# Four weight pairs of the second expert wait for the second block's rows

### Which function is being tuned?

```python
def moe_ffn(x2, router_w, router_bias, w_exp_gate, w_exp_up, w_exp_down):
    n_tok, d = x2.shape
    n_asg = n_tok * TOP_K
    expert_idx, gates = route(x2, router_w, router_bias)
    flat_e = expert_idx.reshape(-1)
    order = jnp.argsort(flat_e)
    sorted_e = flat_e[order]
    tok = order // TOP_K
    counts = jnp.bincount(flat_e, length=N_EXPERTS)
    padded = (counts + MOE_BLOCK - 1) // MOE_BLOCK * MOE_BLOCK
    ...
    buf = jnp.zeros((n_blocks * MOE_BLOCK, d), x2.dtype).at[dest].set(x2[tok])
    ...
    def expert_block(args):
        xb, e = args
        hb = jax.nn.silu(xb @ w_exp_gate[e]) * (xb @ w_exp_up[e])
        return hb @ w_exp_down[e]

    yb = lax.map(expert_block, (buf.reshape(n_blocks, MOE_BLOCK, d), block_expert))
    y_sorted = yb.reshape(n_blocks * MOE_BLOCK, d)[dest]
    g_sorted = gates.reshape(-1)[order].astype(x2.dtype)
    return jax.ops.segment_sum(y_sorted * g_sorted[:, None], tok, num_segments=n_tok)
```

### What does the change do?

A new semaphore, `dealt`, is raised by GpSimd once in each layer, after the second block's rows have landed in `xg`. SyncE waits for it before it issues pair 2 of the second expert, so that pairs 2 to 5 of that expert, and all loads that follow in SyncE's order, come after it. Pairs 0 and 1 (`RA // 2` is 2) go out as before. GpSimd itself now waits for the rows before it goes on to the loop over the blocks.

```diff
@@ SyncE, per layer
                     for t in range(PAIRS):
                         sp.wait_ge(w_lo[2 * t], N_EXP * ly + 2)
                         sp.wait_ge(w_lo[2 * t + 1], N_EXP * ly + 2)
+                        if t == RA // 2:
+                            sp.wait_ge(*due("dealt", 1))
                         land(1, [t])
@@ GpSimd, per layer
                     pool.wait_ge(scat, 16 * 2 * TT * (ly + 1))
                     pool.dma_start(xg[:, :], xbuf[1]).then_inc(xg_in, 16)
+                    pool.wait_ge(xg_in, xg_goal)
+                    pool.sem_inc(S["dealt"], 1)
```

More of the change, by code:

```diff
@@ L231, in build @@
             sc nm ex pn ptr pte pv mla opd vd stdd lnx lng lnb lnp x1d x1e lg sgd used_d pfx nbd
-            rwd lbm lbd cntd chain_d mixs_l mixs_m nz lnm lnm_p chosen scd rowsd c4d xal
+            dealt rwd lbm lbd cntd chain_d mixs_l mixs_m nz lnm lnm_p chosen scd rowsd c4d xal
             xbt hbt sgs hbd xbh xbh2 xbl htt hth htl yevd allst
@@ L247, in build @@
                    sc=HEADS * TT, nm=HEADS * TT, ex=HEADS * TT, pn=HEADS * TT, ptr=HEADS * TT, pte=HEADS * TT, pv=HEADS, mla=HEADS, opd=2 + TT,
-                   vd=2 * TT, stdd=2 * TT, lnx=2 * TT, lng=2 * TT, lnb=TT + 1, lnp=TT - 1, lnm=TT + 1, rwd=1, lbm=1, lbd=1, cntd=1, lnm_p=TT - 1, x1d=TT, x1e=TT, lg=TT, sgd=TT,
+                   vd=2 * TT, stdd=2 * TT, lnx=2 * TT, lng=2 * TT, lnb=TT + 1, lnp=TT - 1, lnm=TT + 1, dealt=1, rwd=1, lbm=1, lbd=1, cntd=1, lnm_p=TT - 1, x1d=TT, x1e=TT, lg=TT, sgd=TT,
                    used_d=1, pfx=1, nbd=1, mixs_l=1, mixs_m=1, chosen=1, scd=1, rowsd=1, c4d=1, xal=TT, allst=1, sp_abs=1, sp_exp=1, pad=1)
```

### What does the profiler show before the change?

The page is one execution under the profiler, slowest core; times in us unless marked ns, Lnnn a source line. Parts: engine busy times, 40 slices in busy tenths (PEclk is TensorE's granted clock), DMA queues, the critical chain, the costliest instruction groups (busy, mean ns, idle before and its releaser), DMA issues.

```text
span 1270.8 us, 17557 instructions
## 1 busy us (share of the span) xinstructions
PE 1108.7 (87%) x5264; PEld 899.2 (71%) x5265; DVE 936.5 (74%) x1204; ACT 814.1 (64%) x1055; POOL 149.3 (12%) x142
## 2 busy tenths in 40 slices
PE   7999989993999999996189999899939999999940
PEld 6877666883888888885078776568828888888840
DVE  5367574787799999995753674847868999999737
ACT  4225654363899999994232366543639999999821
POOL 0200011021000000001812000010300000000026
PEclk9999999997999999999589999999969999999985
DMA  9932111159799999976412221212589999999643
GB/s 367 363 119 75 46 67 67 67 186 394 272 369 385 404 392 394 393 284 234 168 67 86 72 75 34 66 67 95 225 348 336 368 393 392 396 405 393 260 128 134
DMA packets 55191, 298.14 MB, mean 235 GB/s; under 512 B 6896, under 2 KB 7152, under 8 KB 30064
## 3 DMA queue, kind: packets, MB, share of 16 engines
q1 hardware_dynamic: 44208, 259.36, 53.3%
q0 software_dynamic: 10944, 38.28, 8.4%
HBM read 263.54 MB, written 34.08 MB: 234 GB/s over the span
## 4 chain that ended last, share of the span: by engine, by line
PE 78%; DVE 10%; issue 4%; DMA 3%; ACT 2%; POOL 2%; POOLq 0%; ACTq 0%; DVEq 0%; SPq 0%
PE bank L379 22%; PE bank L381 22%; PE bank L380 22%; PE bank L603 2%; DVE x L1354 2%; POOL xbuf L1418 2%; PE bank L489 1%; DMA xg<-xbuf 1%; PE bank L565 1%; PE bank L647 1%; DMA yg<-xbuf,small 1%; PE bank L480 1%; PE bank L481 1%; DVE xc L1107 1%; PE bank L532 1%
## 5 line engine op out<-in xcount | busy, mean ns | idle before, releaser
L1280 DVE TENSOR_TENSOR lo_b<-raw_b,hi_b 128x1024 fp32r<-128x1024 f32 x240 | 280.7, 1221 | 34.1 <-ACT hi_b L885 33.6
L885 ACT ACTIVATE hi_b<-raw_b 128x1024 fp32r<-128x1024 f32 x240 | 238.3, 1056 | 8.3 <-DMA raw_b<-we_in 4.5
L1280 DVE TENSOR_TENSOR lo_a<-raw_a,hi_a 128x1024 fp32r<-128x1024 f32 x120 | 139.5, 1221 | 7.4 <-ACT hi_a L885 7.0
L695 ACT ACTIVATE hi_a<-raw_a 128x1024 fp32r<-128x1024 f32 (+1 forms) x62 | 61.6, 999 | 110.3 <-PE bank L381 110.3
L885 ACT ACTIVATE hi_a<-raw_a 128x1024 fp32r<-128x1024 f32 x120 | 118.1, 1050 | 13.1 <-DMA raw_a<-we_in 8.7
L379 PE MATMUL bank<-xt_hi,hi_a 128*128 128x512 f32 x272 | 108.1, 398 | 2.9 <-DVE xt_lo L970 2.9
L379 PE MATMUL bank<-hi_a,xb_hi 128*128 128x512 f32 x256 | 104.5, 408 | 3.9 <-DVE xb_lo L1286 3.9
L380 PE MATMUL bank<-xt_lo,hi_a 128*128 128x512 f32 x272 | 106.8, 393 | 0.0
L381 PE MATMUL bank<-xt_hi,lo_a 128*128 128x512 f32 x272 | 106.8, 393 | 0.0
L379 PE MATMUL bank<-hi_b,ht_hi 128*128 128x512 f32 x256 | 102.5, 400 | 1.7 <-ACT yb L899 1.7
L380 PE MATMUL bank<-lo_a,xb_hi 128*128 128x512 f32 x256 | 101.6, 397 | 0.0
(11 more groups left out here) (254 smaller groups left out, 2353.0 us busy)
## 6 DMA issues: line engine op xcount, KB each, us to landing
raw_b<-we_in SPq DMA_DIRECT2D x128, 1024.0 KB, 7.7
raw_a<-we_in SPq DMA_DIRECT2D x64, 1024.0 KB, 8.1
raw_a<-wm_in SPq DMA_DIRECT2D x54, 512.0 KB, 4.3
xbuf<-cst SPq DMA_DIRECT2D x25, 512.0 KB, 7.2
xbuf<-yb POOLq DMA_DIRECT2D x17, 384.0 KB, 6.9
raw_a<-wm_in SPq DMA_DIRECT2D x16, 384.0 KB, 2.9
xg<-xbuf POOLq DMA_DIRECT2D x16, 384.0 KB, 8.5
lnbc<-ln_in SPq DMA_DIRECT2D x4, 1024.0 KB, 7.7
```

The costliest lines, as they stand in the source:

```text
L695: nc.scalar.activation(hi(n % RA)[:, 0:w], raw(n % RA)[:, 0:w], ACT.Copy).then_inc(S["a_hi"], 1)
L885: nc.scalar.activation(hi(j), raw(j), ACT.Copy).then_inc(w_hi[j], 1)
L1280: nc.vector.tensor_tensor(lo(j), raw(j), f(hi(j)), ALU.subtract).then_inc(w_lo[j], 1)
```

### What were the times without the change?

| | before |
|---|---|
| median of 3 runs | 1270.16 us (1269.12 to 1275.17) |
| the profiled execution's own time | 1272.32 us |
| its span in the trace | 1270.8 us |
| TensorE matmul busy | 1108.7 us, 87% |
| VectorE busy | 936.5 us, 74% |
| ScalarE busy | 814.1 us, 64% |
| mean granted TensorE clock | 0.944 |
| HBM read, written | 263.54 MB, 34.08 MB |

### Did it help?

Faster: a run takes 0.57% less time than it did.

| | before | with the change |
|---|---|---|
| median of 9 runs each | 1275.17 us (1269.12 to 1279.78) | 1265.61 us (1262.82 to 1269.59) |
| profiled execution, its own time | 1272.32 us | 1268.17 us |
| its span | 1270.8 us | 1266.6 us |
| mean granted TensorE clock | 0.944 | 0.943 |

The ratio is 0.9943, with a 95% interval of 0.992 to 0.9966: faster by 0.57%, or 7.3 us of 1275. The two medians stand 9.6 us apart, which is inside that interval. The forecast was 12.6 us.

What follows compares the result with a forecast made beforehand. TensorE was taken to bound the kernel nearly everywhere (87% busy), but at the change it waits for the second block's rows. Saving 6.3 us per layer, 12.6 in both, takes 1270.2 to 1257.6, say 1258 us, range 1249 to 1267.

Steps and rivals of the forecast that it cites:

- a start 6.3 us sooner in each layer: Second expert's first products: predicted near 312 instead of 318.4, a gain of 6.3 us per layer, 12.6 us in both.
- TensorE's 20 us wait for the rows: First layer, after the first expert's products: TensorE stands still from about 295 until 315.00, when the rows have landed.
- a scatter bound by its own descriptors: Scatter, rival: rows still land at 315, start slips to about 326, giving 1285 us; chance of over 0.5% slower 0.09.
- 4.2 MB at 0.42 MB per us, 10 us of shorter scatter: Scatter of the second block's rows: 4.2 MB of weights taken out of its way, ending it near 297 instead of 306.9.
- The rows' fetch on an empty queue, 4 us against 8: Load of the rows into `xg` after the scatter: estimated 4 us instead of 8 under load, landing near 301.
- Late pairs 2 and 3 take 11 us between the landing of the rows and the start: Second expert's held weights: leave at 301, land near 305.5 and 308; splits and evictions add 4 us, start near 312.
- The third expert's weights land by about 316: Loads behind the hold: pairs 4 and 5 and the third expert's weights arrive before TensorE needs them, keeping the gain.
- Both layers alike, and the stretches between unchanged: Whole kernel: the 6.3 us gain counted once in each layer, 12.6 us in both, and taken whole off 1270.2.

### Why was the prediction right about the way and wrong about the size?

The main cause of the measured gain: with four weight pairs held back, 2.1 MB instead of 6.3 MB of weights run beside the 4.2 MB scatter, TensorE turns the second block's rows 12.1 us sooner, and after the wait for the late pairs the second expert's products start 4.2 us sooner, 36.5 us after the first scatter instead of 40.7. At the end of the first layer 4.0 us of that are left, and 3.0 us at the end of the second (315.8 us from its first scatter to its last eviction before, 312.8 after). The sum, 7.0 us, agrees with the measured 7.3 us (ratio 0.9943, interval 0.992 to 0.9966). The forecast was a start 6.3 us sooner in each layer (318.4 less 312, which is 6.4), kept whole to the end.

- **What bounds the kernel there.** The prediction took TensorE's 20 us wait for the rows, released by scatter and fetch, as the place of the gain. Right: that wait fell to 7.9 us. Without any weights beside the scatter the rows were asked for 16.3 us after its first issue, with two pairs 21.6 us, with four 26.5 us, with no hold 29.2 us. The rival, a scatter bound by its own descriptors, would have left 29.2 unchanged.
- **The step that failed: 4.2 MB at 0.42 MB per us, 10 us of shorter scatter.** It saved 7.6 us (29.2 to 21.6; the four other kernels that let the same two pairs go first asked for the rows at 20.4 to 21.5), and the rows landed at 303.2, not 301. The forecast counted all weights that moved before the rows were asked for as standing ahead of the scatter. Holding back pairs 4 and 5 alone saved 2.7 us, holding back pairs 2 and 3 as well 4.9 us more: only pairs 2 and 3 cost the scatter what the forecast had for each 2.1 MB, 5 us. The queues of the kernel before show that from 302 to 306.92 nearly only weights moved (packets, MB, share):

```profile
q1 hardware_dynamic: 275, 2.05, 98.8%
q0 software_dynamic: 24, 0.05, 2.8%
```

  The 2.05 MB of weights lay in the scatter's tail, a wait of 4.9 us for its last 0.05 MB and its completion. With the change the tail is still 2.2 us, from 297.4 to 299.56, with hardly a byte in it:

```profile
q0 software_dynamic: 17, 0.04, 4.8%
```

  So taking the weights out of the tail saved 2.7 us and not 4.9. The Trainium skill, "DMA: Bandwidth & Descriptors", section "Anatomy of one DMA — SWDGE (gpsimd) path", puts the fixed part of a transfer, mostly the wait for the write's receipt, at about 2.0 us. The tail's 2.2 us is of that size, but in this trace the last packets still passed at 298.7, and only 0.9 us came after them.
- **The rows' fetch on an empty queue, 4 us against 8.** Right: 3.6 us. By the Trainium skill, same page and section (2.0 us and the bytes at 436 GB/s), the 0.5 MB would take 3.2 us, an estimate; the trace's 3.6 decides.
- **Late pairs 2 and 3 take 11 us between the landing of the rows and the start.** Right: 11.3 us (303.16 to 314.50), with ScalarE waiting 9.8 us for pair 2. With only pairs 4 and 5 held, the start came 3.4 us behind the rows and 2.9 us earlier than with the change.
- **The third expert's weights land by about 316, before TensorE needs them, so the gain reaches the end.** Wrong on the landing, and this caps the gain: ScalarE waited for the third expert's first pair until 319.6. At the change's own start this cost little (pair 0 four us sooner moved the first layer's end 0.5 us forward and the second's 0.5 us back), but an earlier start is not kept whole. With only pairs 4 and 5 held, the second expert started 7.1 us sooner than before the change, more than the forecast's 6.3, and that kernel too gained only 8.5 us (0.9933) and not 12.6: ScalarE waited 8.2 us for the third expert's first pair, and 5.7 us reached the end of the first layer, 4.4 us that of the second. With all four pairs held and the rows evicted ahead of the late pairs, the start was 6.5 us sooner than with the change, and the layer ended where it did with the change; TensorE waited 2.8 us for `hb` at the next turn and went on at the low clock. With the third expert's pairs moved forward in the queue as well, the layer ended 3.9 us sooner. The hold stops all weights that follow in SyncE's order: the weight queue stood empty from the end of pair 1, about 294, until 303.2, and the 5.2 MB up to the third expert's first pair then took 16.4 us.
- **Both layers alike, and the stretches between unchanged.** This was taken for granted, and it is off by 2.8 us in the profiled pair. The first layer's scatter was issued 0.3 us later (278.00 against 277.68). The first layer's experts ended 3.65 us earlier (591.26 against 594.91), but the second layer's scatter was issued only 1.1 us earlier (906.85 against 907.98). TensorE's granted clock was lower in the mixing half between them. One window, 800 to 840, with its length, the busy time of PE, PEld, DVE, ACT, POOL, then PEclk, DMA share, GB/s; first the kernel before:

```profile
800.00:840.00 40.00, 34.24 (x150) 23.30 (x149) 30.25 (x52) 22.04 (x46) 3.86 (x3) 1.00 0.22 80
```

  and with the change:

```profile
800.00:840.00 40.00, 34.96 (x141) 24.03 (x140) 26.79 (x48) 20.85 (x42) 2.58 (x2) 0.91 0.24 79
```

  Of the nine executions with the change, four have a mean clock of 0.943 or 0.944 and take 1268.2 to 1269.6 us, five have 0.947 or 0.948 and take 1262.8 to 1265.6 us. The profiled one is of the first kind. The profiled executions of all eight kernels fall into two groups as well: between the first layer's end and the second layer's scatter lie 313.0 to 313.2 us in five of them and 315.5 to 315.9 us in three, these with a mean clock of 0.93 from 800 to 850. Kernels with the hold are in both groups, so the 2.5 us do not follow from the hold as such. Why the clock falls in some executions was not tried.

### What carries over to other kernels?

Holding loads back behind a scatter buys what the scatter loses to them, less a tail of its own, and costs the silence of the weight queue until they are let go: count both, down to the first load that is next in order and not only to the held ones. Release the hold as early as the data allows: released when the scatters had landed, before the 0.5 MB of rows was fetched, the same hold was worth 10.6 us instead of 7.3 (ratio 0.9917 against 0.9943; their intervals overlap, and in the profiled execution part of the difference is a clock that came back sooner in the first layer). Before pulling a start forward by reordering an engine's work, look at the next wait on the supply: a start 6.5 us sooner was worth nothing at the layer's end until the third expert's loads were moved forward too.

### What did the runs show of the hardware?

- The cost of the weights beside the scatter was 2.5 us per MB for the first 2.1 MB (16.3 to 21.6 us) and 2.3 for the next (to 26.5), about the rate of the full queues. The last 2.1 MB, which passed mostly in the scatter's tail, cost 1.3 us per MB (to 29.2). Where both queues had work, 294 to 296 before the change, the two moved equally many packets (packets, MB, share):

```profile
q1 hardware_dynamic: 69, 0.57, 67.0%
q0 software_dynamic: 69, 0.27, 33.8%
```

  The Trainium skill, "DMA: Bandwidth & Descriptors", section "Queues, rings and completion order", says that each DMA engine takes turns between its queues packet by packet. The trace's 69 packets of either queue agree with that; a packet of weights was about twice as large, so two bytes of weights went to one of scatter.
- A single scatter stream moved 0.72 MB in 2 us (280 to 282 with all weights held), 360 GB/s, so its descriptors did not hold it to the 0.27 MB in 2 us that it moved beside the weights.
- TensorE's clock came back at very different delays. TensorE stopped at about 295, and its granted clock was at the lower level (0.50, 1.2 GHz) from 297 to 301 on, depending on the kernel. Before the change it was back 8.7 us after the turn of the rows began, with only pairs 4 and 5 held 8.4 us, with the hold released at the scatter's landing 2.8 us in the first layer and 9.2 us in the second, though the work after the turn was the same and without long gaps; with the change, where a second wait of 7 us follows the turn, 17 us (320.2). So the earlier turn of the rows did not bring the clock back before the products: 5.7 us of the second expert's products still ran slowly, 5.3 us before. What makes the difference between 2.8 and 9.2 us was not tried.
